# Two neighbouring rows of w_down for each partition: ten weight tiles read in pieces of 8 KB

**Profile.** The page is one execution under the profiler, slowest core; times in us unless marked ns, Lnnn a source line. Parts: engine busy times, 40 slices in busy tenths (PEclk is TensorE's granted clock), DMA queues, the critical chain, the costliest instruction groups (busy, mean ns, idle before and its releaser), DMA issues.

```text
span 173.9 us, 2207 instructions; the slowest of 8 cores (172.1 to 173.9 us)
## 1 busy us (share of the span) xinstructions
PE 147.4 (85%) x870; PEld 87.9 (51%) x870; DVE 47.8 (28%) x94; ACT 44.2 (25%) x74; POOL 28.2 (16%) x50
## 2 busy tenths in 40 slices
PE   0699999999999999759999999999825989765780
PEld 0558888888883356548644333333201356432440
DVE  1565345553423836874031000000000310000011
ACT  2535522455247054594011000000001311100020
POOL 2424233099912000010200100000000000000001
PEclk9999999999999999996999999999997899999999
DMA  5899999999999999999999999999999999999402
GB/s 137 222 332 304 354 332 285 283 309 314 277 322 345 329 344 352 334 342 330 329 324 347 321 345 355 323 355 334 345 340 331 350 325 339 332 329 330 182 8 60
DMA packets 13123, 52.81 MB, mean 304 GB/s; under 512 B 2049, under 2 KB 2614, under 8 KB 11064
## 3 DMA queue, kind: packets, MB, share of 16 engines
q1 hardware_dynamic: 12796, 52.50, 91.9%
q10 hardware_dynamic: 316, 0.17, 0.3%
HBM read 52.39 MB, written 0.27 MB: 303 GB/s over the span
## 4 chain that ended last, share of the span: by engine, by line
PE 46%; issue 44%; ACT 3%; DMA 2%; DVE 2%; POOLq 0%; POOL 0%; SPq 0%
PE ps L683 9%; PE ps L685 8%; PE ps L684 8%; PE ps L745 4%; PE ps L844 4%; DMA land<-in_w_in 2%; PE ps L828 2%; PE ps L890 1%; PE ps L697 1%; PE ps L777 1%; PE ps L700 1%; PE ps L854 1%; DVE bias L574 1%; ACT L464 1%; PE ps L884 1%
## 5 line engine op out<-in xcount | busy, mean ns | idle before, releaser
L890 PE MATMUL ps<-land,h 128*64 128x512 f32 (+1 forms) x192 | 40.4, 578 | 6.0 <-DMA land<-in_w_up 6.0
L890 PEld LDWEIGHTS ps<-land,h 128*64 128x64 f32 x192 | 14.3, 141 | 31.1 <-issue 29.5
L934 PE MATMUL ps<-land,bias 128*64 128x256 f32 x176 | 21.0, 384 | 6.8 <-DMA land<-in_w_down 6.1
L934 PEld LDWEIGHTS ps<-land,bias 128*64 128x64 f32 x176 | 12.0, 136 | 15.0 <-DMA land<-in_w_down 7.1
L662 DVE SCALAR_TENSOR_TENSOR v<-ps,small,kT 128x512 f32<-128x512 f32 (+1 forms) x3 | 2.1, 707 | 42.1 <-PE ps L890 42.1
L486 ACT ACTIVATE kT<-ps,small 128x512 f32<-128x512 f32 (+1 forms) x3 | 2.0, 652 | 45.1 <-PE ps L890 45.1
L683 PE MATMUL ps<-w_hi,h 128*128 128x512 f32 x32 | 12.6, 393 | 0.0
L387 POOL TENSOR_TENSOR small<-small 128x1 f32<-128x1 f32 x1 | 0.5, 537 | 73.4 <-DVE small L673 73.4
L684 PE MATMUL ps<-w_lo,h 128*128 128x512 f32 x32 | 12.5, 389 | 0.0
L685 PE MATMUL ps<-w_hi,h 128*128 128x512 f32 x32 | 12.5, 389 | 0.0
L520 DVE TENSOR_TENSOR w_lo<-land,w_hi 128x1024 fp32r<-128x1024 f32 (+1 forms) x9 | 10.2, 1130 | 3.2 <-ACT w_hi L417 1.8
(11 more groups left out here) (142 smaller groups left out, 185.9 us busy)
## 6 DMA issues: line engine op xcount, KB each, us to landing
land<-in_w_gate SPq DMA_DIRECT2D x8, 1408.0 KB, 21.1
land<-in_w_up SPq DMA_DIRECT2D x8, 1408.0 KB, 21.2
land<-in_w_down SPq DMA_DIRECT2D x11, 1024.0 KB, 22.8
land<-in_w_in SPq DMA_DIRECT2D x19, 512.0 KB, 11.9
land<-in_w_out SPq DMA_DIRECT2D x8, 512.0 KB, 17.4
land<-in_xT SPq DMA_DIRECT2D x8, 256.0 KB, 9.6
land<-in_w_in SPq DMA_DIRECT2D x2, 256.0 KB, 4.5
near<-rel_by_distance SPq DMA_DIRECT2D x4, 96.0 KB, 10.6
```

What stands on the lines that cost most here:

```text
L890: last = pe.matmul(ps[s * OWN:(s + 1) * OWN, bank + j, 0:n], h2[:, k % 4, k // 4, :], raw(kind, k)[:, s * HALF_FF + c0:s * HALF_FF + c0 + ...
L934: last = pe.matmul(ps[n * OWN:(n + 1) * OWN, OUT_BANK[q], 0:256], actT[:, c, s * OWN:(s + 1) * OWN], raw("d", c)[:, at:at + 256], start=Fa ...
```

**Old kernel.**

| what | before |
|---|---|
| time, median of 3 runs | 174.67 us (174.41 to 175.5) |
| the profiled execution: its time; span of its slowest core | 175.64 us; 173.9 us |
| spans of the 8 cores | 172.1 to 173.9 us |
| PE busy | 147.4 us (85% of the span) |
| DVE busy; ACT busy | 47.8 us; 44.2 us |
| DMA moved; mean rate | 52.81 MB; 304 GB/s |
| DMA packets; of these under 8 KB | 13123; 11064 |
| PE matmuls of the inner products (L890) | 40.4 us busy |
| PE matmuls of w_down (L934) | 21.0 us busy, 6.8 us idle before them |

**Computes.**

```python
D_MODEL = 1024
SEQ = 512
D_FF = -(-(8 * D_MODEL) // (3 * 256)) * 256      # 2816
...
    x = x + y @ w_out[l]
    h = rms_norm(x, norm_ffn[l])
    x = x + (jax.nn.silu(h @ w_gate[l]) * (h @ w_up[l])) @ w_down[l]
return rms_norm(x, norm_final)
```

**Modification.** Tiles 0 to 9 of `w_down` are cut another way. Tile c now takes 256 neighbouring rows from half c % 2, beginning at row 256 (c // 2) of that half, and partition p gets rows 2p and 2p+1 of them, which lie side by side in memory: 8 KB in one piece. Tile 10 is read as before. To match, the turns of the first ten groups of 128 inner columns take every second column of `prod` (even ones of 256, then odd ones), and `down(c)` uses one half of the tokens' rows with two turned groups, where it used two halves with one group. The number, sizes and order of transfers, turns, copies and matmuls are the same.

```diff
+                if i < FT - 1:
+
+                    first = i % 2 * HALF_FF + 2 * P * (i // 2)
+                    return t["w_down"][first:first + 2 * P, :].rearrange("(p e) n -> p (e n)", e=2)
                 return t["w_down"].rearrange("(s r) n -> r s n", s=2)[P * i:P * (i + 1), :, :]
...
-                if kind in ("q", "d"):
+                if kind == "q" or (kind, i) == ("d", FT - 1):
                     place = place.rearrange("p (k n) -> p k n", k=2)
...
                 for c in range(n // P):
-                    last = pe.transpose(ps[:, j, c * P:(c + 1) * P], prod[:, c0 + c * P:c0 + (c + 1) * P],
-                                        ident[:, :])
+                    if c0 // P + c < FT - 1:
+
+                        first = c0 + 2 * P * (c // 2) + c % 2
+                        tile = prod[:, first:first + 2 * P - 1:2]
+                    else:
+                        tile = prod[:, c0 + c * P:c0 + (c + 1) * P]
+                    last = pe.transpose(ps[:, j, c * P:(c + 1) * P], tile, ident[:, :])
...
                 wait_landed(pe, "d", c)
-                for s in range(2):
+                for r in range(2):
+                    f, s = (2 * (c // 2) + r, c % 2) if c < FT - 1 else (c, r)
                     for q in range(2):
                         for n in range(2):
-                            at = s * D + n * HALF + q * 256
+                            at = r * D + n * HALF + q * 256
                             last = pe.matmul(ps[n * OWN:(n + 1) * OWN, OUT_BANK[q], 0:256],
-                                             actT[:, c, s * OWN:(s + 1) * OWN], raw("d", c)[:, at:at + 256],
-                                             start=False, stop=c == FT - 1 and s == 1)
-                        if q == 0 and c == FT - 1 and s == 1:
+                                             actT[:, f, s * OWN:(s + 1) * OWN], raw("d", c)[:, at:at + 256],
+                                             start=False, stop=c == FT - 1 and r == 1)
+                        if q == 0 and c == FT - 1 and r == 1:
                             last.then_inc(half_done, 1)
```

**Forecast.** The prediction took the stream of weights to bound the kernel where the change acts. From 174.67 us it took 0.3 us for larger pieces, with nothing for issuing and the stride swallowed: 174.4 us, range 172.9 to 175.6 us.

**After the run.** The edit saved 0.55% of the run time.

Over 22 runs of each kernel in the same comparison, the time went from 174.94 us to 174.22 us (medians). The ratio is 0.9945 with a 95% interval of 0.9925 to 0.9966: 0.96 us faster (0.59 to 1.31 us), worked out as the distance of the ratio and of its bounds from 1, times 174.94 us. The ratio leaves out the few executions in which a part of the chip ran slower, so the medians, which hold them all, lie only 0.72 us apart. The effect is small, but clear of the noise.

The account below looks back on a forecast made before the run.

Parts of the forecast that it names:

- What bounds the end: Late w_down tiles: the stream of weights bounds the kernel, TensorE waiting before each; about 7.5 us after the last start untouched.
- What the larger pieces are worth: Ten w_down tiles, 31 us at 335 GB/s: 0 to 0.4 us gained, at most 1.2 us; 0.3 us put.
- Fewer packets to issue give nothing: Issue of w_down: no gain from fewer packets, since a tile is issued 22.8 us before it lands.
- The strided turns: Ten turns with 8-byte stride: some 1.6 us if doubled, about 1.1 us delaying tile 4, swallowed before the last tile.
- The engines' uneven end: End of w_down: rival, slowest DMA engine ends 1.5 us later, 176.2 us; chance of slower by over 1%: 0.09.
- The total: Whole kernel: 174.67 - 0.3 = 174.4 us, with a chance of 0.79 for within 1%.

**Why the prediction was right, and its one term too small.**

The main cause of the measured 0.96 us is the smaller number of packets in which the same bytes of w_down are read. Each packet costs its DMA engine about 9 ns beside its bytes (84, 159 and 309 ns for 2, 4 and 8 KB, at the median), the engines are busy all the time while w_down streams (share 0.98 to 1.01), and the change takes 80 packets from each engine. 80 x 9 ns is 0.72 us, and the busy time of one engine in that stretch fell by 0.64 us. The runs bear this out: with the rows of the change read in the old pieces of 4 KB the ratio went back to 0.9997 (0.9969 to 1.0026), with them in pieces of 8 KB and the strided turns left out it was 0.9952 (0.9922 to 0.9982), again with 0.64 us less of busy time than in pieces of 4 KB, and with the rows of before in pieces of 2 KB it was 1.0081 (1.0050 to 1.0112).

- **What bounds the end.** The prediction said that the stream of weights does, because TensorE waits for w_down before each late tile. Right for the slowest core, which sets the time: after the change it waits still, 0.54 us before the last tile. The margin is thin. The prediction read the waits as 0.90 us before one of the late tiles and longer before the next ones, but the one before the last tile was 0.52 us. In later profiles, on cores whose matmuls ran a fifth slower (2.33 us for a tile instead of 1.95), that wait fell to 0.14 us on the slowest core, and another core did not wait for its last seven tiles at all.
- **What the larger pieces are worth.** The prediction put 0.3 us, from the gate and up stretch with its 11 KB pieces: less than 1% better, at most 1.2 us. Measured were 0.96 us (0.59 to 1.31). The mechanism and the bound held; the likeliest size was too small by a factor of three, and the measured one lies outside the 0 to 0.4 us that it gave first. The step that failed was the comparison of rates between two stages: one window of w_down gave 340 GB/s and the next 329, a spread of 3%, and the effect looked for was 2% of that stretch (0.64 us of 34.60 us). With such a yardstick the term could only be bounded. The times of single packets would have given it: (2 x 159 - 309) ns x 80 = 0.72 us.
- **Fewer packets to issue give nothing.** Right. SyncE was held up 37 us before and 26 us after while it issued w_down, and 46 us with pieces of 2 KB, but the DMA engines' share stayed at 0.98 to 1.01 in each case.
- **The strided turns.** The prediction allowed them twice their time, 1.6 us for ten, and said that the waits before the late tiles swallow it. The conclusion was right and the allowance far too large: four turns take 0.74 us with the stride and 0.66 us before, three take 0.61 us and 0.55 us (a single one 283 ns and 273 ns at the median, the first of each group 385 ns and 328 ns), so all of them cost 0.2 us. Taking the stride out left the gain as it was within the intervals (0.9952 beside 0.9945).
- **The engines' uneven end.** The rival that coarser pieces spread less evenly, with an end 1.5 us later, did not come. The last tile kept its 4 KB pieces, and between 110 us and the end of its last w_down packet an engine stood idle for 2.2 us before and 2.0 us after, as a mean over all engines and cores. In the profiles the last tile's matmuls began at 166.46 us before and 164.52 us after, but 1.6 of these 1.9 us had arisen ahead of the stage: the last packet of gate and up ended at 132.0 us and 130.4 us.
- **The total.** 174.4 us was forecast and 174.22 us measured, but part of that closeness is luck: the likeliest gain was a third of the measured one, and the kernel before had a median of 174.67 us in the first three runs and 174.94 us in all 22.

What stays open: the fixed cost under load. From the means in w_down, two packets of 4 KB cost 6 ns more than one of 8 KB (2 x 193.0 - 380.0), while two of 2 KB cost 11 ns more than one of 4 KB (2 x 103.2 - 195.5, both from the later comparison of three kernels). So 9 ns is the value at the median, and the means lie on both sides of it. The packets' 0.64 us also falls short of the measured 0.96 us, though within its interval. From the last gate and up packet to the last one of w_down, as a mean over the 8 cores, 34.4 us became 33.8 us by the change, and 34.9 us in pieces of 4 KB stood beside 33.8 us in pieces of 8 KB for the rows of the change, so the traces hold savings on both sides of 0.96 us. Whether the region of the rows adds some tenths of a microsecond is not settled. Nor is the number of packets parted from the length of the stretch that one partition reads in memory: in the kernel that reads the rows of the change in pieces of 4 KB, the two pieces of a partition lay 512 KB apart. Rows 2p and 2p+1 read in two pieces of 4 KB would part the two; that kernel was not run.

**What to carry to other kernels.**

Where the share of the DMA engines is 1.00 and a stage ends on a landing, count the packets for each engine and price them by single packets of two sizes (twice the small one less the large one), not by the rates of windows. Two rows that lie side by side in memory can share a partition if the contraction index is permuted the same way on the other operand. The permutation here cost a stride in a transpose, some 20 ns for each, in a place where TensorE waits anyway.

**What the runs showed of the hardware.**

Doubling a piece from 4 KB to 8 KB still paid: the cores moved 337 to 341 GB/s from 130 to 160 us, in place of 328 to 334. With the engines at a share of 1.00, an average 4 KB packet took 193 ns against a median of 159 ns, so the packets' times spread far above the median. What stretches them was not tried. The Trainium skill, HBM Reference, section "Specifications (TRN2)", gives an effective 358 GB/s for a core when both cores of a pair stream. The runs stayed below that figure, at 315 to 341 GB/s over 30 us, and the rate followed the size of the pieces: a limit on the bytes alone would not explain that.

The clock of TensorE differed between cores in the later runs (mean granted clock 0.885 to 0.983 over the span in the run with near rows in pieces of 4 KB), yet the spans of its 8 cores lay within 173.8 to 176.3 us. Its core 0, at 0.893, waited for none of the last seven tiles and spanned 174.6 us; its core 2, at 0.983, waited before each of them and spanned 174.3 us. The waits for the stream took up most of the difference.
